# A decoder layer on eight cores: keys and values of all head pairs computed ahead of the attention, the convolution in one run, the first gain spread by TensorE

## The edit

The pieces are laid and loaded in another order: values 0, GLU, values 1, keys 0, q, keys 1, ga, keys 2, gc, keys 3 to 6, co, keys 7, then ao, wo and the MLP. TensorE computes all keys and values first; the scores of pair 0 stand ahead of the keys of pair 7. The values of all pairs (v_rows, v_tail) and the keys of all pairs (keys_early, keys_rest) are kept; keys alternate between two pairs of PSUM banks. The attention then runs over all pairs with two buffers of probs: the scores of pair p + 1 are issued ahead of the turning of pair p. The scores take each head's 64 rows of q_cols in place of the zero-padded q_pad. GpSimd multiplies its 28 convolution steps in one run. The first norm's gain comes as one row, which TensorE spreads over the partitions by a product with ones, instead of a broadcast DMA of 512 KB. The ring has 18 rooms; four rooms of its own (raw_first) come free after four pieces of the values, and w_hi and w_lo have four buffers for the first values. So 34 rooms stand against 37. The core of the diff, blank lines left out:

```diff
...
-FILL = {1: "ga", 5: "gc", 6: "co"}
-CONV_STEP_AT = {0: 3, 1: 8, 2: 11, 3: 21}
 _add_unit("v", 0, chunks=1)
+_add_unit("glu", chunks=4)
+_add(("v", 1))
+_add(("k", 0), [0])
 _add_unit("q")
-_add_unit("glu", chunks=4)
-_add(("k", 0), [0])
-for _p in range(PAIRS):
-    if _p in FILL:
-        _add_unit(FILL[_p])
-    if _p == 3:
-        _add(("v", 1))
-    if _p < PAIRS - 1:
-        _add(("k", _p + 1), [0])
+_add(("k", 1), [0])
+_add_unit("ga")
+_add(("k", 2), [0])
+_add_unit("gc")
+for _p in range(3, 7):
+    _add(("k", _p), [0])
+_add_unit("co")
+_add(("k", 7), [0])
 _add_unit("ao")
...
+FIRST_BUFS = 4
...
+def split_room(j):
+    return j if j < FIRST_BUFS else j % SPLIT_BUFS
+def room_before(j):
+    return j - FIRST_BUFS if j < FIRST_BUFS + SPLIT_BUFS else j - SPLIT_BUFS
...
-RING = 25
+RING = 18
+FIRST_ROOMS = 2 * (FIRST_BUFS - SPLIT_BUFS)
 HN_ROOMS, SPLIT_ROOMS = 8, 2 * SPLIT_BUFS
-N_SLOTS = RING + HN_ROOMS + SPLIT_ROOMS
+N_SLOTS = RING + FIRST_ROOMS + HN_ROOMS + SPLIT_ROOMS
...
-TAIL_BANK = {0: 2, 1: 6}
+TAIL_BANK = {0: 2, 1: 3}
 OWN_BANK, TURNED_BANK = 6, 7
...
 def value_bank(v, t):
-    return (0 if v else 4) + t
+    return 4 + t
+def key_bank(p):
+    return p % 2 * 4
...
+        v_rows = sb("v_rows", [P, 2, FULL, CHUNK])
+        v_tail = sb("v_tail", [P, 2, P])
...
+        keys_early = sb("keys_early", [P, 5, T])
...
+        keys_rest = sb("keys_rest", [P, PAIRS - 5, T])
+        q_cols = sb("q_cols", [P, KT, OWN])
...
+            probs_2 = late("probs", [P, 2, T])
...
+        def k_ps(p):
+            return two_banks(key_bank(p))
...
+                elif former == "first":
+                    sp.wait_ge(split_done, FIRST_BUFS)
...
+            sp.dma_start(gain_row[:, :], gain_mix.unsqueeze(0)).then_inc(gain_in, 16)
             load_x(0)
-            sp.dma_start(gain_bc[:, :], gain_mix.partition_broadcast(P)).then_inc(gain_in, 16)
...
             sp.dma_start(prm[:, :, :], prm_in).then_inc(prm_in_s, 16)
-            for s in range(16, N_PIECES):
+            sp.dma_start(cst[:, P:], consts[:, P:]).then_inc(cst_in, 16)
+            late_loaded = False
+            for s in range(12, N_PIECES):
                 load(s)
-                if s == PIECE_AT[("wo", 1), PER_CHUNK - 1]:
-                    sp.wait_ge(scored, PAIRS)
+                if FORMER[s] == "splits" and not late_loaded:
+                    late_loaded = True
+                    sp.wait_ge(scored, 1)
                     for f in range(2):
                         sp.dma_start(x_late[f * OWN:(f + 1) * OWN, :], x_own[HALO:XO, f * CHUNK:(f + 1) * CHUNK]).then_inc(late_in, 16)
                 if s == PIECE_AT[("up", 3), 3]:
-                    sp.wait_ge(pv_done, PAIRS)
+                    sp.wait_ge(scored, 3)
...
             select_heads(0)
             select_heads(1)
             pool.wait_ge(taps_halved, 1)
             pool.wait_ge(u_ready, 2)
-            done = 0
+            for i in range(POOL_STEPS):
+                multiply_taps(i)
             for p in range(2, PAIRS):
-                end = CONV_STEP_AT.get(p - 1, POOL_STEPS)
-                for i in range(done, end):
-                    multiply_taps(i)
-                done = end
                 select_heads(p)
...
             def copy_keys(p):
                 act.wait_ge(split_done, last_split(("k", p)) + 1)
-                if p >= 2:
-                    act.wait_ge(scored, p - 1)
-                A(keys_t[:, p % 2, :], k_ps, ACT.Copy).then_inc(k_copied, 1)
+                A(keys_of(p), k_ps(p), ACT.Copy).then_inc(k_copied, 1)
...
            for p in range(PAIRS):
-                exponential(p)
-                if p < 2:
-                    high_w(split_of(("k", p + 2)))
-                if p == 2:
-                    high_w(split_of(("v", 1), 0))
...
+                if p + 1 < PAIRS:
+                    exponential(p + 1)
+                copy_probs(p)
...
-                                       op0=ALU.mult, op1=ALU.mult).then_inc(x_normed, 1)
+                if n == 0:
+                    dve.wait_ge(gain_spread, 1)
+                elif n == 1:
+                    dve.wait_ge(gain_kept, 1)
+                V.scalar_tensor_tensor(out=x_rows[0:r, n, :], in0=x_rows[0:r, n, :], scalar=rstd[0:r, n:n + 1],
+                                       in1=gain_bc[0:r, :] if n else gain_ps, op0=ALU.mult, op1=ALU.mult).then_inc(x_normed, 1)
...
-                V.tensor_tensor_reduce(probs[:, :], s_ps, mask, 1.0, 3.0e38, ALU.add, ALU.min,
-                                       lowest[:, p:p + 1]).then_inc(lowest_s, 1)
+                if p >= 2:
+                    dve.wait_ge(p_turned, p - 1)
+                V.tensor_tensor_reduce(probs_of(p), s_ps, mask, 1.0, 3.0e38, ALU.add, ALU.min, lowest[:, p:p + 1]).then_inc(lowest_s, 1)
...
             scale_x(0)
+            V.tensor_copy(gain_bc[:, :], gain_ps).then_inc(gain_kept, 1)
+            low_w(0)
             scale_x(1)
             low_x(0)
-            low_w(0)
+            low_w(1)
             low_x(1)
-            low_w(1)
+            low_w(2)
+            low_w(3)
             scale_x(2)
+            low_x(2)
             scale_x(3)
-            low_x(2)
+            scale_x(OWN_TILE)
             low_x(3)
-            low_w(2)
-            scale_x(OWN_TILE)
+            low_x(OWN_TILE)
+            low_w(split_of(("v", 1), 0))
+            copy_values(0)
+            low_w(split_of(("v", 1), 1))
             dve.wait_ge(wf_hi_s, 1)
             V.tensor_tensor(wf[:, :, F_LO:], wf_raw[:, :, :], wf[:, :, 0:H].bitcast(F32), ALU.subtract).then_inc(wf_lo_s, 1)
-            low_x(OWN_TILE)
...
+            dve.wait_ge(cst_in, 16)
             glu_bias("glu_value")
             glu_bias("glu_gate")
             glu_bias_halo()
-            dve.wait_ge(cst_in, 16)
+            low_w(split_of(("v", 1), 2))
+            glu_product()
+            low_w(split_of(("v", 1), 3))
+            add_taps(3)
+            low_w(split_of(("k", 0)))
+            add_taps(5)
+            copy_values(1)
+            low_w(split_of(("k", 1)))
+            add_taps(8)
+            low_w(split_of(("k", 2)))
+            forget_chain()
+            add_taps(14)
+            low_w(split_of(("k", 3)))
+            add_taps(20)
+            low_w(split_of(("k", 4)))
+            add_taps(CONV_STEPS)
+            dve.wait_ge(conv_sum, CONV_STEPS)
+            V.tensor_tensor(cv[:, :, :], cv[:, :, :], part(R_CB), ALU.add).then_inc(conv_s, 1)
+            dve.wait_ge(conv_s, 1)
+            sum_features(cv[:, :, :], 0, conv_summed)
+            low_w(split_of(("k", 5)))
+            centre()
+            low_w(split_of(("k", 6)))
+            norm_and_silu()
+            low_w(split_of(("k", 7)))
+            row_lowest(0)
+            conv_out()
             for p in range(PAIRS):
-                row_lowest(p)
-                if p == 0:
-                    glu_product()
-                elif p != 4:
+                normalise(p)
+                if p + 1 < PAIRS:
+                    row_lowest(p + 1)
+                if p:
                     take_out(p - 1)
...
                 if p == 0:
+                    pe.wait_ge(dve_took, DVE_TAKES["glu_halo"])
+                elif p == 1:
                     pe.wait_ge(f_step, 2)
-                elif p == 4:
-                    pe.wait_ge(v_by_act, 4)
-                    pe.wait_ge(v_by_dve, 3)
                 else:
-                    pe.wait_ge(k_copied, p)
...
                     pe.wait_ge(act_took, ACT_TAKES["q"])
+                    pe.wait_ge(v_by_act, 6)
                 else:
                     pe.wait_ge(lowest_s, p)
-                if p == 4:
-                    pe.wait_ge(v_by_act, 5)
-                    pe.wait_ge(v_by_dve, 4)
-                for h in range(2):
-                    half = slice(h * HALF, (h + 1) * HALF)
-                    mm(s_ps[:, half], q_pad[:, p, :], keys_t[:, p % 2, half], start=True, stop=False)
+                for n in range(2):
+                    for h in range(2):
+                        rows, half = slice(h * HD, (h + 1) * HD), slice((n + h) % 2 * HALF, ((n + h) % 2 + 1) * HALF)
+                        mm(s_ps[rows, half], q_cols[rows, p, :], keys_of(p)[rows, half], start=True, stop=False)
...
+                    pe.wait_ge(pt_tail, p)
                 for t in range(FULL):
                     cols = slice(t * P, (t + 1) * P)
-                    nc.tensor.transpose(pt_ps[:, cols], probs[:, cols], ident)
-                nc.tensor.transpose(pt_tail_ps, probs[:, T - TAIL:], ident).then_inc(p_turned, 1)
+                    nc.tensor.transpose(pt_ps[:, cols], probs_of(p)[:, cols], ident)
+                mm(ps[strip(p), PT_TAIL_BANK, 0:P], probs_of(p)[:, T - TAIL:], ident, start=True, stop=True).then_inc(p_turned, 1)
...
+            pe.wait_ge(gain_in, 16)
+            pe.wait_ge(ones_set, 1)
+            for h in range(2):
+                half = slice(h * CHUNK, (h + 1) * CHUNK)
```

(190 more changed lines are left out.)

294 lines of the change are left out of this document (122 added, 172 removed).

## The program it belongs to

```python
D_MODEL, SEQ, N_META, N_HEADS, HEAD_DIM, CONV_WIDTH, D_FF = 1024, 512, 16, 16, 64, 31, 4096
...
def forgetting_attention(q, k, v, fg_logit):
    ...
    log_f = jax.nn.log_sigmoid(fg_logit.astype(jnp.float32))
    cum = jnp.transpose(jnp.cumsum(log_f, axis=1), (0, 2, 1))
    ...
        s = s + cum[:, :, q0:q1, None] - cum[:, :, None, :q1]
        ...
        s = jnp.where(causal, s, -jnp.inf)
        p = jax.nn.softmax(s, axis=-1).astype(v.dtype)
        outs.append(jnp.einsum('bhqk,bkhd->bhqd', p, v[:, :q1]))
...
        hn = rms_norm(h_res, norm_mix_gain[l])
        w_l = w_in[l]
        part = lambda i: hn @ w_l[:, o[i]:o[i + 1]]
        ...
        glu_in = part(4) + b_glu[l]
        gate_attn = jax.nn.sigmoid(part(5))
        gate_conv = jax.nn.sigmoid(part(6))

        a = forgetting_attention(q, k, v, fg).reshape(B, T, D_ATTN) @ w_attn_out[l]

        u = glu_in[..., :D_CONV] * jax.nn.sigmoid(glu_in[..., D_CONV:])
        c = causal_depthwise_conv(u, conv_dw_w[l], conv_dw_b[l])
        c = jax.nn.silu(layer_norm(c, conv_ln_gain[l], conv_ln_bias[l]))
        c = c @ w_conv_out[l] + b_conv_out[l]

        h_res = h_res + (gate_attn * a + gate_conv * c) @ w_out[l]

        hn = rms_norm(h_res, norm_mlp_gain[l])
        h_res = h_res + jnp.square(jax.nn.relu(hn @ w_mlp_up[l])) @ w_mlp_down[l]
    y = rms_norm(h_res, final_norm_gain)
    return y[:, N_META:]
```

## Where the time went without the edit

| | before |
|---|---|
| time, median of 3 runs | 378.89 us (378.23 to 380.52) |
| profiled execution, its own time | 379.11 us |
| its span, slowest core | 377.1 us |
| TensorE busy (matmul) | 295.6 us (78%) |
| VectorE, ScalarE, GpSimd busy | 99.6, 76.7, 47.4 us |
| DMA | 80.23 MB, mean 213 GB/s |
| chain that ended last | PE 62%, DMA 17%, issue 7% |

### One profiled run, no edit

How to read it: one execution, slowest core, us unless ns; L and a number is a source line. 1 busy time by engine, 2 the same in 40 slices (tenths; PEclk the granted TensorE clock), 3 DMA queues, 4 the chain that set the end, 5 groups by cost and what they waited for, 6 DMA issues and landing times.

```text
span 377.1 us, 4069 instructions; the slowest of 8 cores (371.6 to 377.1 us)
## 1 busy us (share of the span) xinstructions
PE 295.6 (78%) x1660; PEld 172.1 (46%) x1660; DVE 99.6 (26%) x162; ACT 76.7 (20%) x125; POOL 47.4 (13%) x50
## 2 busy tenths in 40 slices
PE   0667969999999497995458149999799898787772
PEld 0555657222985395774458123856223332122221
DVE  1641322311283334215322583503210000000001
ACT  3621221621332113122031002602100100000021
POOL 1000010000052434008700800000000000000000
PEclk9996969999999969999587668999988888868886
DMA  8999994119999990114003004903999999999971
GB/s 167 306 329 334 332 308 164 67 25 285 334 348 335 334 326 23 56 57 132 35 2 111 0 0 151 289 9 62 300 319 298 343 349 351 295 336 340 345 282 28
DMA packets 22701, 80.23 MB, mean 213 GB/s; under 512 B 2606, under 2 KB 2990, under 8 KB 22684
## 3 DMA queue, kind: packets, MB, share of 16 engines
q1 hardware_dynamic: 22684, 79.98, 65.9%
HBM read 79.71 MB, written 0.26 MB: 212 GB/s over the span
## 4 chain that ended last, share of the span: by engine, by line
PE 62%; DMA 17%; issue 7%; DVE 4%; ACT 4%; POOL 3%; SPq 0%; DVEq 0%; ACTq 0%
PE ps L979 20%; PE ps L1041 14%; PE ps L940 11%; DMA ring<-weights 10%; DMA raw_hn<-weights 5%; PE ps L996 4%; POOL products L440 3%; PE ps L1057 3%; DMA x_rows<-x_all 2%; PE ps L1084 2%; PE ps L998 2%; DVE w_lo L674 2%; PE ps L926 1%; ACT w_hi L488 1%; PE ps L966 1%
## 5 line engine op out<-in xcount | busy, mean ns | idle before, releaser
L440 POOL TENSOR_TENSOR products<-u,prm 128x496 f32<-128x496 f32 x28 | 41.5, 1516 | 124.5 <-DVE cv L750 67.3
L1041 PE MATMUL ps<-hn_hi,w_hi 128*128 128x264 f32 x128 | 28.8, 309 | 13.3 <-DVE v_rows L685 9.4
L940 PE MATMUL ps<-w_hi,hn_hi 128*128 128x512 f32 x64 | 28.9, 451 | 9.9 <-DVE w_lo L674 4.9
L979 PE MATMUL ps<-ring,cv 128*64 128x512 f32 x124 | 33.7, 678 | 1.1 <-DMA ring<-weights 0.8
L674 DVE TENSOR_TENSOR w_lo<-ring,w_hi 128x1024 fp32r<-128x1024 f32 x16 | 20.9, 1312 | 32.3 <-ACT w_hi L488 32.3
L1041 PEld LDWEIGHTS ps<-hn_hi,w_hi 128*128 128x128 f32 x128 | 21.9, 208 | 16.4 <-issue 12.1
L1041 PE MATMUL ps<-hn_lo,w_hi 128*128 128x264 f32 x128 | 27.7, 300 | 0.0
L940 PE MATMUL ps<-w_lo,hn_hi 128*128 128x512 f32 x64 | 27.7, 432 | 0.0
L1041 PE MATMUL ps<-hn_hi,w_lo 128*128 128x264 f32 x128 | 27.6, 299 | 0.0
L940 PE MATMUL ps<-w_hi,hn_lo 128*128 128x512 f32 x64 | 27.6, 431 | 0.0
L979 PE MATMUL ps<-ring,f_own 128*64 128x512 f32 x68 | 21.3, 730 | 5.4 <-DMA ring<-weights 5.4
(11 more groups left out here) (150 smaller groups left out, 344.7 us busy)
## 6 DMA issues: line engine op xcount, KB each, us to landing
ring<-weights SPq DMA_DIRECT2D x120, 512.0 KB, 17.7
raw_hn<-weights SPq DMA_DIRECT2D x16, 512.0 KB, 18.8
raw_split<-weights SPq DMA_DIRECT2D x8, 512.0 KB, 18.9
x_rows<-x_all SPq DMA_DIRECT2D x4, 512.0 KB, 10.6
gain_bc<-gain_mix SPq DMA_DIRECT2D x1, 512.0 KB, 7.3
x_rows<-x_own SPq DMA_DIRECT2D x1, 384.0 KB
cst<-consts SPq DMA_DIRECT2D x1, 319.0 KB, 16.4
x_late<-x_own SPq DMA_DIRECT2D x2, 128.0 KB, 3.2
```

The costliest lines, as they stand in the source:

```text
L440: nc.gpsimd.tensor_tensor(products[i % 2][:, :, :], windows, taps, ALU.mult).then_inc(conv_mult, 1)
L940: last = mm(ps[:, value_bank(v, t), :], a[:, k, rows], b, start=k == 0 and n == 0, stop=k == KT - 1 and n == 2)
L979: last = mm(ps[f * OWN:(f + 1) * OWN, bank, :], st[:, k, :], raw_of(s)[:, kk * CHUNK:(kk + 1) * CHUNK], start=start and n == 0 and kk == 0 ...
L1041: last = mm(k_ps[:, half], w, a[:, k, half], start=k == 0 and n == 0, stop=k == KT - 1 and n == 2)
```

## Expected

TensorE, working or waiting for the convolution, was taken to bound the kernel up to the attention's end, the weights' DMA behind it. 219 us to the last ao step plus 87 us gave 306 us, 8 times in 10 between 295 and 324.

## Timing with the edit

The edit saved 14.6% of the run time.

| | before | after |
|---|---|---|
| time, median | 379.7 us (378.2 to 391.6, with later runs) | 324.15 us (323.63 to 348.78) |
| ratio, 95% interval | | 0.854 (0.848 to 0.860) |
| profiled execution, its own time | 379.1 us | 324.1 us |
| its span, slowest core | 377.1 us | 322.0 us |
| TensorE busy (matmul) | 295.6 us (78%) | 294.5 us (91%) |

The account below looks back on a forecast made before the run.

Parts of the forecast that it names:

- the front at full clock: Up to the attention's end: 14 us off for work at full clock instead, last ao step near 219 us, not 270.
- The sum: Whole kernel: 219 us to the last ao step plus 87 us behind it make 306 us.
- 5 us for a slower clock in the tail: Behind the attention: 5 us added for a clock a little below full, within the 87 us.
- The front's waits: Before the attention's end: 32 us off, from waits of scores 17.0, keys 9.4 and feature mean 5.3 us.
- 3 us for joints: Up to the attention's end: 3 us added for new joints, against the savings.
- The cause behind the 17 us: Scores wait 17.0 us in front of their sequencer, as select_heads stands behind the multiplications in GpSimd's queue.
- The start: First values: 8 us off, as they start earlier and are less cut up.
- The tail: Behind the attention: 87 us from 107, weights the limit, 12 late rooms filling during the attention.
- 12 of joints, 7 of norm, 5 for the clock: Tail: 12 us of joints, 7 for the final norm, 5 for the clock, beside nine units' 63 us.

## Review

### Why the prediction was right in its direction and missed its range

The forecast was 306 us, from 295 to 324; measured were 324.15 us, 18 above the forecast and just past the range's end. The changed kernel is 55 us faster because TensorE no longer stands still for the convolution between the head pairs, because the weights of the MLP are loaded into 12 further rooms while the attention still runs, and because the first values end sooner. On cores at full clock these are worth about 18, 18 and 11 us. It did not reach 306 us because TensorE's granted clock fell to 0.81 in the keys and values on most cores, which costs the slowest core about 18 us.

In this part "the mark" is the turning of the last attention projection, with which the work up to the end of the attention is done; the tail is all behind it (the output projection, the MLP and the final norm). A core "at full clock" is one that is never at 0.81.

**The step that failed: the front at full clock.** The sum took the work up to the end of the attention at full clock (it even took off 14 us for work that would run at it instead of the lower one) and set the mark at 219 us. It had 5 us for a slower clock in the tail and nothing for one in the front, though one of its own rows showed 0.81 on the slowest core, from 340 to 360 us. On six of eight cores of the profiled execution the dense keys and values ran at a granted clock of 0.81, so that a unit of 32 matmuls took 8.56 us in place of 7.02, and the mark stood at 242.4 us. On the two cores at full clock it stood at 224.7 and 225.1 us, and they ended at 302.6 and 302.9 us. The time is that of the slowest core, hence 322 us of span. The 17.7 us between 242.4 and 224.7 are the clock's price.

Run again on another chip, the same kernel took 307.2 us in the one execution in which no core fell to 0.81, and 318.6 to 320.3 us in five in which two did, the profiled one of them in the MLP. With zeros multiplied in all dense stages, and every instruction and transfer as before, none of 32 clock records fell (0.977 to 0.981) and the time was 307.5 us. So the level depends on what the array multiplies, and busy time alone does not bring it. That test caught the 0.81 in the MLP; that the 0.81 in the keys has the same origin is likely by its equal level, but was not shown alone; dense keys and values with their true data also ran at 1.00 on all eight cores of two profiled executions. What decides on which cores and in which stage it comes is open: one program on one chip had it in some executions and not in others.

The level 0.81 is neither of the two levels 1.00 (2.4 GHz) and 0.50 (1.2 GHz) that the traces of this case show around waits (in the kernel before, core 3, a pair's scores took 2.10 us behind a wait, where the clock was 0.50, and 1.16 us where it was 1.00). The Trainium skill has it in "TensorE: Matmul & The Clock Gate", Part 1, "Seeing it yourself": a peak-current limit that takes a whole die to 13/16 of the clock once three of its cores run dense matmuls, and that all-zero operands do not trip. The traces agree on the level (0.81) and on the zeros. They differ on the extent: here one pair of a die stood at 0.81 in the MLP (315.3 and 316.5 us) while the other pair of that die, with the same program, did not (305.1 and 305.0 us), and in the keys and values of that execution (60 to 80 and 100 to 120 us) all eight cores were dense and had 1.00. The kernel before had the level too: in its MLP, from 280 to 300 us, its slowest core had 0.81 where another had 1.00, and the two spans are 377.1 and 371.7 us. There the weights' DMA was busy throughout (1.00 to 1.01) and hid most of it; the dense front of the changed kernel does not.

**At full clock the sum was near, partly by luck.** Two cores of the changed kernel ended at 302.6 and 302.9 us. The mark came 5.7 us later than forecast there (224.7 for 219 us) and the tail was 9.1 us shorter (77.9 for 87 us); the two errors take each other back in part.

**The front's waits: right for the most part.** The forecast took off 32 us of waits, and with the clock's 14 us and 3 us for joints 43 us between the first values and the mark; on full-clock cores it was 31.7 us. The scores' wait of 17.0 us became 0.3 and the keys' 9.4 us for the second values went, but the feature mean, the mean over the convolution's output that its norm needs, still waits 4.7 us, of 5.3, for the convolution, whose sums are now the last thing ahead of it. The keys behind it run at the lower clock (8.2 and 7.6 us for a pair's keys, 5.9 us elsewhere), 4 us more, and the keys wait 3.0 us for the low parts of their weights. With the multiplication cut to 4 of 31 taps in the changed kernel the wait at the mean is gone and the mark stands at 218.7 us. The same cut took 19 us off the kernel before (361.1 us), and 8 us off the full-clock cores of the changed one (295.3 for 303.0 us). GpSimd's multiplication therefore held the pairs of the old order, and the new order hides it except for 8 us.

**The cause behind the 17 us: only in part the one named.** The prediction put the scores' wait on select_heads, which GpSimd issues behind the convolution's multiplications, and counted the keys' 9.4 us for the second values as a thing of its own. With select_heads put ahead of the multiplications in the old kernel, the scores' wait went, but 10.1 us of it came back at the feature mean (5.3 to 15.4 us), and the time fell by 9 us, ratio 0.976. With the multiplication cut to 4 taps alone, the scores' wait fell from 17.0 to 8.4 us and the keys' from 9.4 to 2.1: that wait was mostly the convolution's as well. This cut brought the mark 21.4 us earlier, and both edits together 26.1 us. The length of the multiplication is the larger cause. How much lies in VectorE's order, which puts the convolution's sums ahead of the next softmax, was not isolated.

**The start: more than forecast.** Forecast 8 us less, measured 11.4 us (the first values' last matmuls moved from 53.8 to 42.3 us).

**The tail: right in its mechanism, too long in its size.** Forecast 87 us from 107, measured 77.9 us at full clock and 79.6 us on the slowest core. Nine units of 7.02 us are 63 us; joints and final norm take 15 us, not the 24 us set down (12 of joints, 7 of norm, 5 for the clock). Room for the weights during the attention is what shortened it: with the 12 late rooms held back until the last scores, full-clock cores took 320.2 to 324.2 us instead of 301.5 to 305.2. The time of that kernel, 325.9 us, hides this, because three of its four executions had no core with the mean clock of 0.89 of the changed kernel's slowest cores; in the fourth two cores had it, and took 338.4 and 337.8 us.

**What made the kernel 55 us faster.** On cores at full clock it is 69 us: 11 us from the earlier and less cut-up first values, 32 us between them and the mark, and 26 us in the tail, 18 of them by the late rooms. Of the 32 us, the convolution's multiplication and its queue account for about 18, an estimate: counted from the end of the first values, both edits save 26.2 us up to the mark of the old kernel, and the shorter multiplication still saves 7.8 us in the new one. The rest, some 13 us, was not isolated. Its largest visible part is the feature mean, which with both edits in the old kernel still waits 10.8 us and in the changed kernel with the short multiplication does not wait. The clock makes the difference between 69 and 55 us: the slowest core ends 19.4 us behind the full-clock core in the changed kernel, and 5.4 us in the kernel before.

### What to carry to other kernels

When a change removes TensorE's waits on all cores at once, price the dense stretch at the slowest granted clock that any core of the profile shows, not at its best, and put both ends in the range. Compare cores by their clock before comparing kernels: by the medians the late rooms were worth 2 us (325.9 against 324.15), by cores of equal clock 17 to 18 us (5 us where the clock was low in the MLP only). A wait read at one semaphore is the worth of its removal only if nothing behind it waits for the same work; look for the next consumer (here the feature mean) before adding it to a sum. And two waits with different names can have one cause: the scores' and the keys' for the second values both shrank when only the convolution's multiplication was shortened (17.0 to 8.4 us, 9.4 to 2.1 us).

### What was not expected of the hardware

- A clock of 0.81, held for well over 100 us on six cores that were busy throughout, while two cores with the same program had 1.00. In the profiled executions of the changed kernel and its variants it came once in the keys and values and three times in the MLP, and always on whole pairs of cores (0 and 1, 2 and 3, 4 and 5, 6 and 7).
- The same instructions with zeros as data kept 1.00 in all four executions.
- The price of the lower clock depends on what else limits the stage: with the late rooms held back, cores at 0.81 in the MLP ended with those at full clock (319.9 to 323.7 and 320.2 to 324.2 us), but two cores at a mean of 0.89 took 338.4 and 337.8 us.
